# Norms of a transformer kernel moved from blocks of their own into the blocks that update the residual

### Which function is being tuned?

```python
for l in range(2):                       # first block
    x = x + g_a * mixer(modulate(rmsnorm(x, mix_g[l]), sh_a, sc_a))
    x = x + g_f * ffn(modulate(rmsnorm(x, ffn_g[l]), sh_f, sc_f))   # l=0: dense SwiGLU, l=1: experts
x = rmsnorm(x, final_norm_g)
# second block (its context has a norm of its own)
x = x + g_a * (concat(y_m, y_a) @ w_out)
x = x + g_f * conv_glu(modulate(rmsnorm(x, norm_ffn), sh_f, sc_f), w_up, conv_w, conv_b, w_down)
return rmsnorm(x, final_norm)
# rmsnorm(x, g) = x * rsqrt(mean(x*x) + 1e-6) * g ; modulate(h, sh, sc) = h * (1 + sc) + sh
```

### What does the change do?

`phase_norm` and its blocks are gone. A class `Norm` adds the steps of the norm to the end of the two kinds of mixer block and of the feed-forward block. ScalarE squares tile k once its update is counted; the ones-matmuls follow the products in TensorE's program; the root reads PSUM with scale and bias, so the mean's own VectorE step is gone, and a one-element root loads the table ahead; gain and shift are applied together by ScalarE. The feed-forward block counts each pair of last products, and the small matmul is gone. VectorE's `mod_finish(1)` moves behind the eighth update. The output is stored in four parts, each behind two tiles. The fillers in the second block's first norm are left out.

```diff
+                dve.memset(K.eps[:], EPS)
...
+class Norm:
+    def __init__(self, K, s, sq, rs, bank, idle, gain, shift, busy=0, out=None):
+        self.K, self.s, self.sq, self.rs, self.bank, self.idle = K, s, sq, rs, bank, idle
+        self.gain, self.shift, self.busy, self.out = gain, shift, busy, out
+    def scalar(self, act):
+        K, s, sq, rs = self.K, self.s, self.sq, self.rs
+        act.activation(rs[:, 0, 0:1], K.eps[:], ACT.Sqrt)
+        for k in range(KT):
+            act.wait_ge(s("updated"), k + 1)
+            act.activation(sq[:, k, :], K.xT[:, k, :], ACT.Square).then_inc(s("squared"), 1)
+        act.wait_ge(s("total"), 1)
+        act.activation(rs[:, 0, :], K.ps[:, self.bank, 0:L], ACT.Sqrt, bias=K.eps[:, 0:1], scale=1.0 / D)\
+           .then_inc(s("norm_root"), 1)
+        if self.out is None:
+            for k in range(KT):
+                act.wait_ge(s("normed"), k + 1)
+                act.activation(K.hT[:, k, :], sq[:, k, :], ACT.Identity, bias=self.shift[:, k:k + 1],
+                               scale=self.gain[:, k:k + 1])
+        else:
+            for k in range(0, KT, 2):
+                act.wait_ge(s("normed"), k + 2)
+                act.dma_start(self.out[:, k:k + 2, :], K.hT[:, k:k + 2, :]).then_inc(s("stored"), 16)
+            act.wait_ge(s("stored"), 16 * (KT // 2))
+    def tensor(self, pe, item):
+        K, s = self.K, self.s
+        for k in range(KT):
+            pe.wait_ge(s("squared"), k + 1)
+            mm = pe.matmul(K.ps[:, self.bank, 0:L], K.a("ones"), self.sq[:, k, :], start=(k == 0), stop=(k == KT - 1))
+            if k == 0:
+                K.stream.free(mm, item)
+        mm.then_inc(s("total"), 1)
+        for _ in range(self.busy):
+            pe.matmul(K.ps[:, self.idle, :], K.a("ident"), K.a("alibi")[:, 0:512], start=True, stop=True)
+    def vector(self, dve, link):
+        K, s, sq, rs = self.K, self.s, self.sq, self.rs
+        dve.wait_ge(s("norm_root"), 1)
+        link(dve.reciprocal(rs[:, 1, :], rs[:, 0, :]))
+        for k in range(KT):
+            if self.out is None:
+                dve.tensor_tensor(sq[:, k, :], K.xT[:, k, :], rs[:, 1, :], ALU.mult).then_inc(s("normed"), 1)
+            else:
+                dve.scalar_tensor_tensor(out=K.hT[:, k, :], in0=K.xT[:, k, :], scalar=self.gain[:, k:k + 1],
+                                         in1=rs[:, 1, :], op0=ALU.mult, op1=ALU.mult).then_inc(s("normed"), 1)
...
+        norm = Norm(K, s, S.rearrange("p a (k t) -> p (a k) t", t=L), rs[:, 0], 4, 5, K.gain[l][:, 1, :],
+                    K.mod[l][:, 0, 24:32], busy=7 if l == 0 else 0)
...
-                pe.wait_ge(s("y"), KT)
-                pe.sem_inc(st.freed[spent[0] % RING], 1)
+                norm.tensor(pe, spent.pop())
...
-                    if i == 6:
-                        mod_finish(1)
                     dve.wait_ge(s("y"), i // 2 * 2 + 2)
                     dve.scalar_tensor_tensor(out=K.xT[:, i, :], in0=K.ps[:, i // 2, (i % 2) * L:(i % 2 + 1) * L],
                                              scalar=K.mod[l][:, 0, 16 + i:17 + i], in1=K.xT[:, i, :], op0=ALU.mult,
-                                             op1=ALU.add)
+                                             op1=ALU.add).then_inc(s("updated"), 1)
+                mod_finish(1)
+                norm.vector(dve, link)
...
+        norm = Norm(K, s, sb("sq", [P, KT, L]), sb("rs", [P, 2, L]), 4, 5, gain, shift, busy=7 if out is None else 0, out=out)
...
-                    if i % CT == CT - 1:
+                        if i == NF - 1 and f % 2 == 1:
+                            mm.then_inc(s("down"), 1)
+                    if i % CT == CT - 1 and i < NF - 1:
...
-                pe.matmul(K.ps[:, 4, 0:1], K.a("ident"), K.a("ones")[:, 0:1], start=True, stop=True).then_inc(s("down"), 1)
+                norm.tensor(pe, items(NF - 1)[2])
...
-                dve.wait_ge(s("down"), 1)
                 for f in range(KT):
+                    dve.wait_ge(s("down"), f // 2 + 1)
                     dve.scalar_tensor_tensor(out=K.xT[:, f, :], in0=K.ps[:, f // 2, (f % 2) * L:(f % 2 + 1) * L],
-                                             scalar=gate[:, f:f + 1], in1=K.xT[:, f, :], op0=ALU.mult, op1=ALU.add)
+                                             scalar=gate[:, f:f + 1], in1=K.xT[:, f, :], op0=ALU.mult, op1=ALU.add)\
+                       .then_inc(s("updated"), 1)
                 if beside:
                     dve.wait_ge(s("summed"), len(units))
                     ada_finish_columns(K, dve, link, sums)
+                norm.vector(dve, link)
...
+        norm = Norm(K, s, B.hc, y, 6, 7, K.gain[2][:, 1, :], K.mod[2][:, 0, 24:32], busy=7)
...
-                keep_busy(K, pe, 12)
...
-        phase_norm(K, "fnorm0", K.xT, K.hT, K.gain[0][:, 1, :], K.mod[0][:, 0, 24:32], busy=7)
-        phase_ffn(K, "ffn0", K.mod[0][:, 0, 40:48], beside=K.ada_ffn)
+        phase_ffn(K, "ffn0", K.mod[0][:, 0, 40:48], K.gain[1][:, 0, :], K.mod[1][:, 0, 0:8], beside=K.ada_ffn)
         mixer(K, 1)
-        phase_norm(K, "fnorm1", K.xT, K.hT, K.gain[1][:, 1, :], K.mod[1][:, 0, 24:32])
         moe(K, A)
         second_mixer(K, A)
-        phase_norm(K, "fnorm2", K.xT, K.hT, K.gain[2][:, 1, :], K.mod[2][:, 0, 24:32], busy=7)
         fw, fb = K.v("fconv_w"), K.v("fconv_b")
         NF = FF // P
-        phase_ffn(K, "ffn2", K.mod[2][:, 0, 40:48],
-                  conv=(lambda j, i: fw[:, j * NF + i:j * NF + i + 1], lambda i: fb[:, i:i + 1]))
-        phase_norm(K, "final2", K.xT, K.hT, K.v("final_g2"), None, out=outT.rearrange("(k p) t -> p k t", p=P))
+        phase_ffn(K, "ffn2", K.mod[2][:, 0, 40:48], K.v("final_g2"), None,
+                  conv=(lambda j, i: fw[:, j * NF + i:j * NF + i + 1], lambda i: fb[:, i:i + 1]),
+                  out=outT.rearrange("(k p) t -> p k t", p=P))
```

### What did one profiled run look like?

How to read it: one execution, slowest core, us unless ns; L and a number is a source line. 1 busy time by engine, 2 the same in 40 slices (tenths; PEclk the granted TensorE clock), 3 DMA queues, 4 the chain that set the end, 5 groups by cost and what they waited for, 6 DMA issues and landing times. The chain is left out here.

```text
span 2336.0 us, 32486 instructions
## 1 busy us (share of the span) xinstructions
PE 2147.6 (92%) x13722; PEld 1410.7 (60%) x13723; DVE 685.8 (29%) x1232; ACT 456.6 (20%) x930; POOL 0.2 (0%) x4
## 2 busy tenths in 40 slices
PE   6999999999978999999987889987999999799997
PEld 3787888867866534444432334432545887578886
DVE  1683325136621020111121221021113554631112
ACT  1332000013321111111121221121212314610001
POOL 0000000000000000000000000000000000000000
PEclk7999999989988999999999999999999899999998
DMA  9664667546224977869989999989996283034440
GB/s 354 210 234 144 223 245 286 185 135 226 91 89 151 357 252 253 304 230 340 327 323 405 409 405 353 331 310 405 371 358 216 89 292 106 1 110 143 145 161 18
DMA packets 221815, 559.88 MB, mean 240 GB/s; under 512 B 12768, under 2 KB 111968, under 8 KB 212192
## 3 DMA queue, kind: packets, MB, share of 16 engines
q1 hardware_dynamic: 215856, 550.22, 65.3%
q10 hardware_dynamic: 5808, 7.36, 0.9%
HBM read 556.50 MB, written 1.05 MB: 239 GB/s over the span
## 5 line engine op out<-in xcount | busy, mean ns | idle before, releaser
L1347 PE MATMUL ps<-hT,ring 128*128 128x256 f32 x1408 | 313.7, 381 | 11.2 <-DMA ring<-in_ffn_w 9.5
L1347 PEld LDWEIGHTS ps<-hT,ring 128*128 128x128 f32 x1408 | 267.6, 191 | 54.5 <-DMA ring<-in_ffn_w 13.2
L1703 PE MATMUL ps<-ring,experts_xg 128*32 128x256 f32 x4608 | 270.1, 388 | 19.6 <-ACT experts_u L1865 8.2
L1907 DVE TENSOR_TENSOR experts_h<-experts_h,experts_u 128x1024 f32<-128x1024 f32 (+1 forms) x64 | 67.0, 1088 | 645.5 <-ACT experts_h L1868 645.5
L1703 PEld LDWEIGHTS ps<-ring,experts_xg 128*32 128x32 f32 x4608 | 158.8, 112 | 124.8 <-issue 31.0
L1696 PE MATMUL ps<-ring,experts_xg 128*64 128x512 f32 (+1 forms) x768 | 159.1, 551 | 39.6 <-DMA ring<-in_moe_w 26.3
L1760 PE MATMUL ps<-ring,experts_hT 128*32 128x512 f32 x1152 | 170.0, 593 | 0.0
L1710 PE MATMUL ps<-ring,experts_xg 128*128 128x512 f32 x352 | 157.7, 601 | 8.8 <-issue 5.6
L1360 PE MATMUL ps<-ffn_h,ring 128*128 128x256 f32 x704 | 159.0, 379 | 0.0
L658 PE MATMUL ps<-hT,ring 128*128 128x256 f32 (+1 forms) x704 | 141.3, 387 | 7.2 <-PEq L354 6.3
L1360 PEld LDWEIGHTS ps<-ffn_h,ring 128*128 128x128 f32 x704 | 133.7, 190 | 18.1
(11 more groups left out here) (415 smaller groups left out, 2235.7 us busy)
## 6 DMA issues: line engine op xcount, KB each, us to landing
ring<-in_moe_w SPq DMA_DIRECT2D x336, 1024.0 KB, 6.5
ring<-in_ada_w SPq DMA_DIRECT2D x48, 1024.0 KB, 7.3
ring<-in_w_in SPq DMA_DIRECT2D x33, 1024.0 KB, 6.7
ring<-in_ffn_w SPq DMA_DIRECT2D x33, 1024.0 KB, 10.4
ring<-in_w_ada SPq DMA_DIRECT2D x24, 1024.0 KB, 7.1
ring<-in_w_up SPq DMA_DIRECT2D x22, 1024.0 KB, 5.0
ring<-in_w_out SPq DMA_DIRECT2D x12, 1024.0 KB, 7.5
ring<-in_w_down SPq DMA_DIRECT2D x11, 1024.0 KB, 4.9
```

The costliest lines, as they stand in the source:

```text
L1347: mm = pe.matmul(up(i, j), w[:, k, (i % CT) * P:(i % CT + 1) * P], K.hT[:, k, :], start=(k == 0), stop=(k == KT - 1))
L1703: mm = pe.matmul(K.ps[32 * j:32 * j + 32, 4 + r // 2, (r % 2) * 256:(r % 2 + 1) * 256], xg[:, k, 32 * t:32 * t + 32], w[:, kk, 256 * c:256 ...
L1907: v = dve.tensor_tensor(h[:, T, 0:w_], h[:, T, 0:w_], u_sb[:, T, 0:w_], ALU.mult)
```

### What were the times without the change?

| | |
|---|---|
| median of three | 2322.3 us (2322.29 to 2327.51) |
| the profiled execution | 2337.77 us, span 2336.0 us |
| TensorE / VectorE / ScalarE busy | 92% / 29% / 20% |
| mean granted TensorE clock | 0.965 |
| DMA | 559.88 MB, mean 240 GB/s |

### Faster or slower?

Change in run time: -0.69%.

The changed kernel took 2308.19 us (median of 5, 2305.13 to 2313.6), the kernel before 2324.11 us (5 runs): a ratio of 0.9931, interval 0.9913 to 0.9949, so about 16 us faster. A second comparison of the same two kernels gave 2309.93 against 2328.12 us, ratio 0.9923 (0.9904 to 0.9942), so about 18 us. I had forecast 24.6 us, in a range that ended at 2306.

The account below looks back on a forecast made before the run. It took a serial chain at five norms, from a block's last product to the next block's first, as the bound. Gains 7.2 + 8.9 + 9.5 - 1 = 24.6 us took 2322.3 to 2297.7 us; predicted 2298, range 2291 to 2306.

Parts of the forecast that it names:

- the charge for the fillers left out: Second block's norms without the 12 fillers: next stage entered at half clock, but at 0.50 from 1821 to 1835 anyway; 1 us lost.
- the rows of shifts: ScalarE's shifts at the end of a norm, counted as 3.3 us in the new chain at the first feed-forward end.
- the slow sums of the old order: First feed-forward end: after TensorE idles 4.8 us, sums take 6.69 us instead of 3.72, at a granted clock of 0.57.
- Mixers: Three mixer ends: sums follow at once, ending near 219.3 not 221.2; VectorE's 0.42 us step dropped; 2.4 us each, 7.2 together.
- First feed-forward end: Updates behind each pair of products: sums end near 480.3, next product at 486.6 instead of 495.47; 8.9 us gained.
- End of the kernel: Last norm and store: last multiply at 2323.2, last store quarter about 3 us, end near 2326.5 instead of 2336.0; 9.5 us.
- The experts keep what is won ahead of them: Experts' stage: ring full at start, so it moves forward whole; the opposite case has its transfers swallow 13.7 us.

### Why was the prediction wrong?

The direction was right, and so was the chain of steps that the change shortens; the size was half as large again as the measured one. I forecast 24.6 us (2298 us, range 2291 to 2306); measured were 16 us (2308.2 against 2324.1, ratio 0.9931, interval 0.9913 to 0.9949) and, in a second comparison, 18 us (ratio 0.9923). Three terms were mis-sized, each by some 2.5 us: the charge for the fillers left out (1 us forecast, 3.5 to 3.9 measured), the rows of shifts (3.3 us forecast, 4.04 measured, at four norms), and the slow sums of the old order (6.7 us in the one trace that I used, 5.4 in two others).

**The main cause of the gain is the shorter chain behind the last product of a block, above all at the two feed-forward ends.** The gap from the first feed-forward block's last product to the next block's first fell from 18.42 to 10.59 us, the one from the kernel's last product to the end of the span from 21.65 to 11.67. Each mixer's gap fell by 1.6 to 1.7 us. With the last norm and the store changed alone the kernel took 2315.9 us, with all but these changed 2315.4, against 2327.5 of before in the same comparison: each half gains by itself, though the two whole times do not give their shares exactly.

Point by point:

- **Mixers, forecast 2.4 us each, found 1.65.** The sums did follow the products at once (sixteen in 3.62 us, where I had reckoned 0.215 us for each, 3.4 in all). The mis-sized term is the row of shifts, which I carried over at 3.3 us from before: with gain and shift both read per partition by ScalarE one activation takes 588 ns instead of 495, and the row 4.04 us. With the gain given back to VectorE the gap was 9.91 us instead of 10.58. Over four norms that is 2.6 us that the forecast did not have.
- **First feed-forward end, forecast 8.9 us, found 7.8 in the two traces.** The same 0.7 us is in it. It is 6.6 us when counted from another execution of the old code at this place, where the slow sums took 5.41 instead of 6.69 us.
- **End of the kernel, forecast 9.5 us, found 10.0.** The last quarter of the store took 2.65 us from the last multiply to the end of the span (forecast 3), the whole one 4.9 from its issue. Counted from another execution of the old end (20.49 us, sums 5.41 instead of 6.61) it is 8.8.
- **The fillers left out ahead of the second block's stage, charged 1 us, cost 3.5 to 3.9.** Here the reasoning failed, and not only a size. I argued that the stage runs at half clock anyway, since the trace of before had the clock at 0.50 for most of its first products (64 of them in 12.6 us). That was one execution, in which the clock fell 1 us after the first product. In three other traces with the fillers it fell 4 us after it, and the 64 products take 9.6 to 9.8 us; without the fillers, in four traces, 13.6 to 13.7. TensorE idle for 10 us enters the stage at 0.50, which is 1.2 GHz; kept busy it enters at 1.00, 2.4 GHz. The changed kernel with the fillers put back took 2302.5 us beside 2309.9 without, with intervals that overlap. Of the 3.9 us the gap ahead gives back 0.36 where the fillers end last.
- **The experts keep what is won ahead of them: right.** Their stage took 1105.6 us after the change, 1102.8 to 1110.1 in all eight traces, with no pattern by how early it began.
- **The clock in the slow sums, read as 3 us at each feed-forward end: right in kind, too large.** In two other executions of the old order it was 1.7 us. With fillers behind the last product and the old order kept, the sums took 3.72 us, but the kernel 2328.05 against 2327.45 us. Most of what the old order costs is the waiting in a row, and the smaller part is the clock.

Together: 4.9 us for three mixers, 6.6 to 7.8 and 8.8 to 10.0 us are 20.3 to 22.7 us; less 3.5 to 3.9 for the fillers leaves 16.4 to 19.2, where 16 and 18 were measured. The Trainium skill's page "TensorE: Matmul & The Clock Gate", section "What's actually happening", warns that the number of slow matmuls varies from run to run of one kernel; the 5.41 and 6.69 us of the same sums bear that out.

The range was too narrow for a second reason: all gaps came from one execution, which at 2337.8 us was slower than any timed one of the kernel before, and five of the six stages differ by 3 to 7 us between executions (the second block's mixer from 252.0 to 259.2).

One more gap moved, and not by the change: the one around the second block's first norms is 27.8 us in three traces, 28.1 in one and 28.5 to 29.0 in four. Among the four are the kernel before and the changed kernel with the last norm in its old form, which differ in all that the change does ahead of this place. The gap follows the time of that norm's first sums. Where they took 3.72 or 5.13 us, ScalarE's root came right behind its table load (changed kernel, second execution):

```profile
1775.69 3.72 PE L2872 MATMUL ps<-snorm_sq,const_a 128*128 128x256 f32 x16 [3.34 <-ACT snorm_sq L2848]
...
1780.99 1.28 ACT L2852 ACT_TABLE_LOAD   x1
1782.28 0.42 ACT L2852 ACTIVATE snorm_root<-snorm_ms 128x256 f32<-128x256 f32 x1
```

Where they took 6.5 to 6.7 us, at a granted clock of 0.55 to 0.57, the root waited for the mean (the changed kernel with the last norm in its old form):

```profile
1774.49 6.59 PE L2960 MATMUL ps<-snorm_sq,const_a 128*128 128x256 f32 x16 [3.34 <-ACT snorm_sq L2936]
...
1779.79 1.28 ACT L2940 ACT_TABLE_LOAD   x1
1781.58 0.42 ACT L2940 ACTIVATE snorm_root<-snorm_ms 128x256 f32<-128x256 f32 x1 [0.51 <-DVE snorm_ms L2969]
```

The 28.1 us are the kernel with the fillers put back, where the fillers end last. Why these sums were slow in some executions and not in others stays open.

### What carries over to other kernels?

When a reduction follows the last products of a block, let its inputs be finished tile by tile behind them; what counts is the length of the chain after the last product, and that is measured as a gap between two rows, which repeats to 0.1 us where the clock is steady, when the whole time does not repeat to 5. Before a filler is dropped because "the clock is low there anyway", look at more than one execution: whether the clock falls at the door or some microseconds later is worth those microseconds at half speed. Moving a per-partition multiply to another engine is not free when that engine's row of steps is the one that ends last.

### What did the runs show of the hardware that I had not expected?

TensorE's clock can fall while its rows show it busy all the time: in the kernel with the fillers put back, PE and its weight loads are busy without a break from 1794.8 us, with products of 16 columns. The granted clock is 1.00 up to 1799 us and 0.50 from there to 1809. It is at 1.00 again from 1810, in the stretch of 256-column products that began at 1804.55. In all four traces with the fillers the clock fell while the small products ran.

The same sums behind an idle TensorE do not take the same time in every execution. Behind the last products of the feed-forward blocks they took 6.69 and 6.61 us in one execution and 5.41 us in two others, with an idle time of 4.0 to 4.8 us ahead of them. In the second block's first norm, with 3.34 us of idle ahead in seven traces, they took 3.72 us in three, 5.13 in one and 6.46 to 6.59 in the other three.
